# A third buffer for the exponentials of the attention heads

**Profiler page.** One profiled execution on the slowest core, in us unless ns is written; L12 is line 12 of the kernel. 1 busy time (PEld: TensorE's weight loads), 2 busy tenths in 40 slices (PEclk: granted clock), 3 DMA queues, 4 the chain that ended last, 5 costly groups with the idle time before them and its releaser, 6 DMA issues.

```text
span 1549.9 us, 18713 instructions; the slowest of 8 cores (1530.1 to 1549.9 us)
## 1 busy us (share of the span) xinstructions
PE 1161.4 (75%) x6232; PEld 559.7 (36%) x6232; DVE 588.4 (38%) x978; ACT 599.8 (39%) x1110; POOL 387.0 (25%) x323
## 2 busy tenths in 40 slices
PE   0268886568888367588999997696465639999998
PEld 0124442222222145334444443343233424444443
DVE  0112333542443067744333333314424764333333
ACT  1045545469988332322121121455484322121211
POOL 2001103130000144442433422111101335224333
PEclk9999998679999778679999998798656869999999
DMA  9961000010000577069074394100003379734702
GB/s 170 193 134 30 28 28 14 0 28 0 1 1 1 72 105 110 1 145 172 10 109 67 73 203 131 39 12 8 13 0 55 19 42 211 111 41 69 109 14 95
DMA packets 61552, 103.29 MB, mean 67 GB/s; under 512 B 12244, under 2 KB 32212, under 8 KB 61460
## 3 DMA queue, kind: packets, MB, share of 16 engines
q0 software_dynamic: 35680, 64.02, 27.2%
q1 hardware_dynamic: 25780, 38.10, 10.2%
HBM read 152.94 MB, written 11.68 MB: 106 GB/s over the span
## 4 chain that ended last, share of the span: by engine, by line
PE 56%; ACT 13%; DVE 10%; issue 9%; DMA 8%; POOL 1%; another core or an unknown queue 0%; DVEq 0%; POOLq 0%; ACTq 0%; SPq 0%
PE pbig_p L822 14%; PE psm_p L810 13%; ACT Eb_S L985 5%; PE pbig_p L521 5%; PE pbig_p L789 4%; PE pbig_a L632 4%; DMA wi_S<-w_in 3%; PE pbig_p L535 3%; PE pbig_a L655 3%; DMA waba_S<-w_ada 2%; PE psm_p L511 1%; PE pbig_p L527 1%; PE psm_x L754 1%; PE pbig_p L585 1%; DMA Cst_S<-st_n 1%
## 5 line engine op out<-in xcount | busy, mean ns | idle before, releaser
L985 ACT ACTIVATE Eb_S<-pbig_a,ssk_S 128x1024 bf16<-128x1024 f32 x144 | 155.9, 1113 | 19.1 <-PE pbig_a L655 17.3
L822 PE MATMUL pbig_p<-wd_S,ub_S 128*128 128x512 bf16 x512 | 115.3, 386 | 4.7 <-DVE ub_S L1424 4.7
L810 PE MATMUL psm_p<-h2T_S,wu_S 128*128 128x512 bf16 x512 | 113.7, 383 | 2.9 <-ACT rl_S L1080 2.9
L810 PE MATMUL psm_p<-h2T_P,wu_P 128*128 128x512 bf16 x512 | 113.6, 383 | 3.0 <-ACT rl_P L1080 3.0
L1621 POOL TENSOR_TENSOR xmid_S<-xmid_S,tmpy_S 128x1024 f32<-128x1024 f32 x32 | 75.0, 2344 | 155.0 <-DVE tmpy_S L1433 155.0
L1621 POOL TENSOR_TENSOR xmid_P<-xmid_P,tmpy_P 128x1024 f32<-128x1024 f32 x32 | 75.0, 2345 | 151.5 <-DVE tmpy_P L1433 151.5
L822 PE MATMUL pbig_p<-wd_P,ub_P 128*128 128x512 bf16 x512 | 112.3, 379 | 0.0
L632 PE MATMUL pbig_a<-QT_S,KT_S 96*128 96x512 bf16 x288 | 87.6, 386 | 26.6 <-ACT Eb_S L985 22.0
L1080 ACT ACTIVATE rl_P<-psm_p 128x512 bf16<-128x512 f32 x64 | 38.1, 597 | 173.2 <-PE psm_p L810 173.2
L1080 ACT ACTIVATE rl_S<-psm_p 128x512 bf16<-128x512 f32 x64 | 38.0, 597 | 167.6 <-PE psm_p L810 166.9
L655 PE MATMUL pbig_a<-Eb_S,V_S 128*128 128x512 bf16 x288 | 87.1, 383 | 0.8 <-ACT Eb_S L985 0.8
(11 more groups left out here) (422 smaller groups left out, 2042.1 us busy)
## 6 DMA issues: line engine op xcount, KB each, us to landing
xt_S<-xs SPq DMA_DIRECT2D x16, 512.0 KB, 4.1
wabb_S<-w_ada POOLq DMA_DIRECT2D x8, 1024.0 KB, 13.4
wu_S<-w_up POOLq DMA_DIRECT2D x4, 2048.0 KB, 24.4
wd_S<-w_dn POOLq DMA_DIRECT2D x4, 2048.0 KB, 35.4
wu_P<-w_up POOLq DMA_DIRECT2D x4, 2048.0 KB, 24.6
wd_P<-w_dn POOLq DMA_DIRECT2D x4, 2048.0 KB, 35.8
wi_S<-w_in POOLq DMA_DIRECT2D x8, 684.0 KB, 41.8
wi_P<-w_in POOLq DMA_DIRECT2D x8, 684.0 KB, 23.4
```

The costliest lines, as they stand in the source:

```text
L810: mm = pe.matmul(ps[:, :], lhsT=J.wu[qq % 2][:, c, fb * 128:(fb + 1) * 128], rhs=J.h2T[:, c, g * 512:(g + 1) * 512], start=c == 0, stop=c ...
L822: mm = pe.matmul(pb[:, nb * 512:(nb + 1) * 512], lhsT=J.ub[g][:, fb, tt * 128:(tt + 1) * 128], rhs=J.wd[qq % 2][:, fb, nb * 512:(nb + 1) * ...
L985: act.activation(out=J.Eb[n % 2][:], in_=where[(j, "st", n)][:, :], func=AF.Exp, scale=J.ssk[:, i, h:h + 1]).then_inc(*at_act(j, "E", n))
```

**Timings so far.**

- median of 3 runs: 1554.57 us
- the profiled execution, its own time: 1551.5 us
- its span on the slowest core (core 1): 1549.9 us
- spans of the eight cores: 1530.1 to 1549.9 us
- mean granted TensorE clock of the dies: 0.894 and 0.889 of full speed
- PE matmuls, ACT, DVE, GpSimd busy: 75%, 39%, 38%, 25% of the span
- first to last exponential of job S: starts at 343.16 and 515.50 us
- heads of job P: 1130.4 to 1177.1 us

**Reference program.**

```python
def one(qi):
    s = jnp.einsum('bqhd,bkhd->bhqk', qi, kf) * scale
    p = jax.nn.softmax(s, axis=-1)
    return jnp.einsum('bhqk,bkhd->bqhd', p, vf)
```

**Patch.** The tile list `Eb` gets three buffers in place of two. The exponential of item n goes to buffer n % 3, pv reads it from there, and ACT waits for pv of item n-3 ahead of exponential n, where it waited for pv of item n-2. The wait for the scores is as before, and so are the two PSUM score tiles, PE's order and every instruction's size.

The third buffer needs 2048 more bytes in each partition. In job S the buffers start where they did, on top of the key-value latents that are spent by then, and the tile `rcpb` of the reciprocals behind them moves up by 2048 bytes, partly over `kr`. In job P the buffers and `rcpb` move to free memory behind the stage's other tensors (`end`), where before they lay over the latents and the first of the keys `KT`.

```diff
@@ -291,11 +291,9 @@
         B.at = junk_at
         J.rt = two("rt", [128, 8, 32], F32)
-        B.at = ckv_at
-        J.Eb = two("Eb", [128, 1024], BF16)
+        B.at = ckv_at if isS else end
+        J.Eb = two("Eb", [128, 1024], BF16, 3)
         J.rcpb = N("rcpb", [128, 1024], F32)
-        B.at = end
-
         B.at = mix
@@ -648,7 +646,7 @@
             if n + 2 < len(items):
                 scores(n + 2)
-            E = J.Eb[n % 2]
+            E = J.Eb[n % 3]
@@ -980,12 +978,12 @@
                 q.wait_ge(*at_pe.of(j, "st", n))
-                q.wait_ge(*at_pe.of(j, "pv", n - 2))
+                q.wait_ge(*at_pe.of(j, "pv", n - 3))
                 if J.isS:
-                    act.activation(out=J.Eb[n % 2][:], in_=where[(j, "st", n)][:, :], func=AF.Exp, scale=J.ssk[:, i, h:h + 1]).then_inc(*at_act(j, "E", n))
+                    act.activation(out=J.Eb[n % 3][:], in_=where[(j, "st", n)][:, :], func=AF.Exp, scale=J.ssk[:, i, h:h + 1]).then_inc(*at_act(j, "E", n))
                 else:
                     for kt, q0, col, w in head_items(J)[i]:
-                        e = act.activation(out=J.Eb[n % 2][:, col:col + w], in_=where[(j, "st", n)][:, col:col + w], func=AF.Exp, scale=J.ssk[:, kt, h:h + 1])
+                        e = act.activation(out=J.Eb[n % 3][:, col:col + w], in_=where[(j, "st", n)][:, col:col + w], func=AF.Exp, scale=J.ssk[:, kt, h:h + 1])
```

**Predicted.** The exponential-scores-pv loop between ACT and PE was taken to bound job S's heads. Savings of 25.0 + 0.4 + 0.8 = 26.2 us took 1554.6 to 1528.4 us, range 1523 to 1541.

**Effect.** Faster: a run takes 1.7% less time than it did.

| | before | after |
|---|---|---|
| median of 7 runs each | 1553.86 us | 1524.94 us |
| ratio, 95% interval | | 0.9825 (0.9801 to 0.9848) |
| profiled execution | 1551.5 us | 1523.67 us |
| span on its slowest core | 1549.9 us (core 1) | 1521.7 us (core 4) |
| heads of job S, first to last exponential start | 172.3 us | 146.5 us |

The change is faster by 1.75% (1.5 to 2.0%). The forecast was 1528.4 us in a range of 1523 to 1541, a saving of 26.2 us. The ratio makes it 27.2 us (23.6 to 30.9), so the forecast is inside what the measurement can tell.

What follows compares the result with a forecast made beforehand.

Steps and rivals of the forecast that it cites:

- The loop of 2.38 us for two items: Job S's heads: exponential 1.12, 0.14 to PE, scores 0.59, pv 0.45, 0.08 back; 1.19 us an item with two buffers.
- What is left is ACT's step, by a small margin over PE: Job S's heads after the change: ACT's rate is the limit, 0.15 us an item over PE's 0.863.
- The score loop of 0.97: Job S's heads without pv in the loop: 1.12 + 0.14 + 0.59 + 0.08 = 1.93 us for two items.
- the 1.12 of the sum: Job S's heads: the exponential's duration in us, as counted in the predicted loop of 1.93 us for two items.
- ACT's step is 1.012 and not 1.10: Job S's heads: 138 steps save 25.0 us; the rival step of 1.10 saves 12.8, giving 1540.6 us, chance 0.13.
- The start saves 0.4: Job S's half-clock start: scores release exponentials two cold matmuls (0.85) earlier; about 0.4 us is left once the clock rises.
- Job P saves 0.8: Job P's start: two ACT stalls, 0.64 and 0.25 us, are waits for pv and go; 0.8 taken of up to 0.9.
- Nothing is added, and the fence passes the saving on: Whole kernel: no added instruction, DMA or byte moved, shifted buffers cost nothing, and what follows job S's heads moves up whole.
- PE would still be seen waiting for an exponential in every item: Profile of the changed kernel, job S's heads: PE waits for exponentials once an item, about 0.15 us each.
- The clock rival: Job S's heads: the clock falls and PE becomes the bound; 1559 us with some 73 us low, 1625 throughout; chance 0.04.
- Nothing was given back behind the fence: mLSTM behind the fence: the rival had its changing clock lose 5 to 10 of the 26 us, about 1536; chance 0.03.

**Why the prediction was right, and where it missed.**

- *The loop of 2.38 us for two items is what bounds the heads.* Shown: with the old wait, or with pv ahead of the scores on PE, it comes back to 0.01 us; with one buffer the loop is paid for each item (3.22, at the low clock).
- *What is left is ACT's step, by a small margin over PE.* Shown from both sides for PE: with an extra matmul it takes over at 1.083 us, with halved exponentials at 0.87. The score loop of 0.97 never was the largest, so no run measures it by itself. In the changed kernel it shows no slack between the starts, as its exponential is recorded as 1.169 and not the 1.12 of the sum; that ACT is the limit rests on the ends of the exponentials.
- *ACT's step is 1.012 and not 1.10.* Right, and slightly less: most steps are 1.005. The prediction read the step from starts; the ends of the very first pair of the kernel before are 1.005 apart already (records of 1.114 and 1.107, starts 1.012 apart). The 138 steps from the sixth exponential to the last took 139.1 us, 1.008 each with the two long ones, against 139.7. The estimate of 1.040 from the Trainium skill ("ScalarE: Activation LUTs", What ACT_TABLE_LOAD costs) would have given 143.5; the trace does not agree, and the measurement decides.
- *The start saves 0.4.* From the first to the sixth exponential are 7.39 us against 7.73 on the two cores shown: 0.34. On the mean of the cores it is 7.24 against 7.68: 0.44.
- *Job P saves 0.8.* From the first exponential to the first logarithm are 6.12 us against 6.98: 0.86. The stage's mean shows 0.5 of it.
- *Nothing is added, and the fence passes the saving on.* The addresses cost nothing, the clock is full in the stretch, and the stages behind begin earlier by what the attention saved. The sum of the terms was 26.2 us; the two attention stages show 26.6 on the mean of the cores.
- *A detail that missed.* I had said that PE would still be seen waiting for an exponential in every item, 0.15 us. The profile puts only 0.9 us in three such waits. The pause exists (0.14 an item, as 1.005 - 0.863, and the scores start 0.14 after the end of each exponential), but a matmul's recorded latency covers it, and it stands only as the weight loads' "issue". I had looked for it in the wrong row.
- *The clock rival* did not occur: once risen, the clock is 1.00 to the end of the stretch on all of these kernels but the one with one buffer. *Nothing was given back behind the fence:* job S's mLSTM has 148.0 us, and 149.8 in the execution on another chip, against 149.3.

The forecast of the total was 3.5 us above the median. The attention came out within 0.4 us of its sum, so the rest is the spread of stages that the change does not touch; on the other chip the changed kernel's median was 1527.01, 1.4 below the forecast. That the total is so near is in part luck, as single totals differ by more.

**What to carry to other kernels.**

When two engines wait for each other in turn and neither is full, write down the loop from one buffer's use to its next, in the order in which each engine issues, and divide it by the items in flight; a further buffer is worth the difference to the next limit, and nothing beyond it. What stands ahead on an engine's queue belongs to the loop even where no semaphore asks for it. Read an instruction's real step from starts that nothing held back, or better from the ends of instructions that follow each other, and not from its duration.

**What the runs showed beside it.**

The recorded duration of an exponential rose from 1.114 to 1.169 us when they followed each other without a wait. It rose by 7 to 9 ns from one to the next, from the seventh to the fourteenth, while the ends stayed 1.005 apart and the starts came 0.997 after one another. So the longer record here is a growing overlap with the one ahead, and no slower engine.

The spread of single totals has one large source. In job P's mLSTM, SyncE waits ahead of the fence for the last store of the states, and its landing varies by core and run. The chain of the kernel before (core 1), of the changed one (core 4), of the old wait with three buffers (core 4), and of the extra matmul (core 3):

```profile
1263.59 12.85 DMA o_n<-Cst_P
```

```profile
1238.10 10.31 DMA o_n<-Cst_P
```

```profile
1265.33 20.96 DMA o_n<-Cst_P
```

```profile
1253.87 19.80 DMA o_n<-Cst_P
```

The last two are of the runs that came out over their expected totals by 3 and 14 us, and their stage took 108.9 and 108.7 us on these cores, against 100.6 and 97.3 on the first two. A third, the halved exponentials with two buffers, was 15 us over; its two slowest cores have 116.6 and 118.0 us for this stage. Why the store lands later there is open. That is why the stages were compared and not the totals.
